# Prompt units of attention behind the QKV products, the samples' preparation within the first five units

**Profile.** One profiled execution on the slowest core, in us unless ns is written; L12 is line 12 of the kernel. 1 busy time (PEld: TensorE's weight loads), 2 busy tenths in 40 slices (PEclk: granted clock), 3 DMA queues, 4 the chain that ended last, 5 costly groups with the idle time before them and its releaser, 6 DMA issues.

```text
span 920.4 us, 12854 instructions
## 1 busy us (share of the span) xinstructions
PE 765.7 (83%) x4895; PEld 476.0 (52%) x4895; DVE 406.2 (44%) x1001; ACT 260.6 (28%) x566; POOL 148.6 (16%) x233
## 2 busy tenths in 40 slices
PE   3899976999999889997813789899999988999740
PEld 2344445858545685554503667644345487555410
DVE  3368695857678551121147657301112162111118
ACT  6020025737011203232122445310024311322113
POOL 1020007100549002333000201000000001323110
PEclk9999996979999799999967889899999979999885
DMA  9462137000432999999879677780131196999946
GB/s 334 153 199 105 51 102 256 21 1 1 160 137 97 333 408 359 410 411 402 309 234 278 157 192 182 198 331 0 48 135 46 68 394 258 405 409 406 397 158 226
DMA packets 75381, 201.81 MB, mean 219 GB/s; under 512 B 14872, under 2 KB 29592, under 8 KB 74264
## 3 DMA queue, kind: packets, MB, share of 16 engines
q1 hardware_dynamic: 58360, 161.77, 49.0%
q0 software_dynamic: 9696, 19.75, 6.1%
q10 hardware_dynamic: 7264, 19.46, 5.8%
HBM read 171.64 MB, written 39.39 MB: 229 GB/s over the span
## 4 chain that ended last, share of the span: by engine, by line
PE 56%; DMA 15%; DVE 15%; ACT 6%; SPq 4%; issue 2%; PEldq 0%; POOL 0%; DVEq 0%; POOLq 0%; PEld 0%; ACTq 0%
PE PSUM L2102 14%; PE PSUM L1905 10%; PE PSUM L1661 8%; PE PSUM L1926 4%; DMA RING<-in_moe_w_up 4%; PE PSUM L1893 3%; DMA RING<-in_attn_w_qkv 3%; PE PSUM L1618 2%; DMA PH<-in_moe_w_up 2%; DVE X L1539 2%; SPq L549 2%; DVE XNT L775 2%; DMA PH<-PH 2%; PE PSUM L1751 2%; PE PSUM L2048 2%
## 5 line engine op out<-in xcount | busy, mean ns | idle before, releaser
L1661 PE MATMUL PSUM<-RING,XNT 128*128 128x512 f32 (+2 forms) x256 | 94.5, 567 | 4.4 <-DMA RING<-in_attn_w_qkv 3.7
L1905 PE MATMUL PSUM<-PH 128*64 128x256 f32 x448 | 85.1, 398 | 8.8 <-DMA PH<-in_moe_w_up 5.5
L2102 PE MATMUL PSUM<-PH,XNT 128*128 128x512 f32 (+1 forms) x220 | 88.1, 593 | 0.3 <-PE PSUM L2102 0.3
L673 POOL DMA_INDIRECT PH<-xn_scratch,PH x32 | 32.6, 1018 | 336.7 <-DVEq L1483 243.7
L1905 PE MATMUL PSUM<-RING,PH 128*64 128x256 f32 x384 | 68.9, 391 | 10.2 <-DMA PH<-in_moe_w_up 5.5
L1618 PE MATMUL PSUM<-ONES,IDENT 128*128 128x128 f32 x348 | 50.0, 315 | 24.7 <-DVEq L1542 24.4
L1514 DVE TENSOR_TENSOR PH<-PH,PSUM 128x128 f32<-128x128 f32 x32 | 9.3, 289 | 135.2 <-ACT PH L996 135.2
L1661 PEld LDWEIGHTS PSUM<-RING,XNT 128*128 128x128 f32 (+1 forms) x256 | 40.3, 177 | 54.1 <-issue 47.7
L1905 PEld LDWEIGHTS PSUM<-PH 128*64 128x64 f32 x448 | 50.7, 144 | 28.1 <-issue 13.7
L1800 PE MATMUL PSUM<-RING,PH 128*128 128x512 f32 (+1 forms) x160 | 63.1, 594 | 0.0
L1618 PEld LDWEIGHTS PSUM<-ONES,IDENT 128*128 128x128 f32 x348 | 48.9, 229 | 25.0 <-DVEq L1542 24.6
(11 more groups left out here) (378 smaller groups left out, 1365.3 us busy)
## 6 DMA issues: line engine op xcount, KB each, us to landing
PH<-in_moe_w_gate SPq DMA_DIRECT2D x28, 512.0 KB, 9.9
PH<-in_moe_w_up SPq DMA_DIRECT2D x28, 512.0 KB, 13.9
RING<-in_moe_w_gate SPq DMA_DIRECT2D x24, 512.0 KB, 11.6
RING<-in_moe_w_up SPq DMA_DIRECT2D x24, 512.0 KB, 16.2
RING<-in_moe_w_down SPq DMA_DIRECT2D x24, 512.0 KB, 13.6
PH<-in_moe_w_down SPq DMA_DIRECT2D x24, 512.0 KB, 14.8
RING<-in_attn_w_qkv SPq DMA_DIRECT2D x4, 1536.0 KB, 18.5
XNT<-in_moe_w_gate SPq DMA_DIRECT2D x12, 512.0 KB, 16.8
```

Source lines behind the costliest of these rows:

```text
L673: pool.indirect_dma_start(out=XG[:, i % 2, :], out_offset=None, in_=xn_d[layer], in_offset=bass.IndirectOffsetOnAxis(ap=IDX[:, i:i + 1], a ...
L1661: last = te.matmul(PSUM[lo:hi, b0 + col // 512, col % 512:col % 512 + n], XT[:, c, t * P:t * P + r], RING[:, c // 2, (c % 2) * QKV + col:( ...
L1905: last = te.matmul(PSUM[m * 64:(m + 1) * 64, 2 + i % 2, 0:2 * FF], XGT[:, i % 2, c, m * 64:(m + 1) * 64], gu[:, :, c, :], start=(c == 0), ...
L2102: last = te.matmul(PSUM[p0:p0 + r, 2 * (i % 2) + w, :], XT[:, c, t * P:t * P + r], slot(SLOT[q])[:, (2 * (c % 3) + w) * 512:(2 * (c % 3) + ...
```

**Old kernel.**

| | before |
|---|---|
| median of 3 runs | 926.14 us (921.26 to 931.64) |
| the profiled execution, its own time | 922.49 us |
| its span | 920.4 us |
| mean granted TensorE clock | 0.916 |
| PE busy | 765.7 us (83%) |
| DVE busy | 406.2 us (44%) |
| ACT busy | 260.6 us (28%) |
| chain that ended last | PE 56%, DMA 15%, DVE 15%, ACT 6%, SyncE's queue 4%, issue 2% |

**Computes.**

```python
q, k, v = split(x @ w_qkv + b_qkv); q, k = rotary(q, pos), rotary(k, pos)
# prompt: 4 blocks of 128 queries, keys of the block and of the one before
# samples: 8 queries each, keys are a cache of 128 rows and the 8 new ones
m = max(max(s), sink)                       # s = q @ k.T / 8, masked
p = exp(s - m)
o = (p / (sum(p) + exp(sink - m))) @ v
y = o @ w_o + b_o
```

**Modification.** The barrier at the end of phase 1 goes: each engine leaves it with a count, and waits for that count only at the end of attention; GpSimd (POOL) waits for the samples' K transposes, the vector blocks and C. The tiles' loop covers the four prompt tiles; of the vector blocks, the seventh moves from behind tile 3 to behind tile 2. The samples' bias stays behind tile 3; their rotation, the transposes of six of the eight K caches, of Q and of K and the copies of them are put into units 0 to 4, through the PSUM banks 4 and 5 that also take the transposed probabilities. Scores and transposed probabilities in SBUF move to the weight ring's fourth slot and the end of its third; the first expert's weights are loaded into another slot, after the samples' K transposes. The two stores of the prompt's last keys and values are issued by ScalarE in unit 0.

```diff
-        SB_ = a.take(2 * 1024).rearrange("p (b n) -> p b n", b=2)
-        PT = a.take(2 * 1024).rearrange("p (b n) -> p b n", b=2)
+        SBPT = RING.rearrange("p k n -> p (k n)")[:, KC * D:KC * D + 4 * 1024].rearrange("p (b n) -> p b n", b=4)
+        SB_, PT = SBPT[:, 0:2], SBPT[:, 2:4]
...
-        ORDER0, ORDER1 = [3, 4, 5, 6, 7, 0, 1, 2, 10, 8, 9, 11], [1, 2, 3, 4, 5, 7, 6, 0, 10, 8, 9, 11]
+        ORDER0, ORDER1 = [5, 4, 3, 6, 7, 0, 1, 2, 10, 8, 9, 11], [1, 2, 3, 4, 5, 7, 6, 0, 10, 8, 9, 11]
...
+                        if layer == 0 and e == 0:
+                            sp.wait_ge(S("k_transposed"), NT)
...
-            end_phase(pool, 1)
+            pool.wait_ge(S("k_transposed"), NT)
+            pool.wait_ge(S("v_ready"), NB)
+            pool.wait_ge(S("c_ready"), 4)
+            pool.sem_inc(phase, 1)
...
+            pool.wait_ge(phase, NENG)
...
+            def kct(i):
+                act.wait_ge(S("ck_transposed"), i + 1)
+                nc.scalar.activation(KCT[:, i, :, :], PSUM[0:64, 4 + i % 2, :].rearrange("p (h k) -> p h k", h=KVH),
+                                     ACT.Copy).then_inc(S("kct_ready"), 1)
+            def sample_copies(i):
+                if i < 3:
+                    kct(2 * i + 2)
+                    kct(2 * i + 3)
+                elif i == 3:
+                    act.wait_ge(S("qk_transposed"), NT)
+                    nc.scalar.activation(QTS.rearrange("p s (h t) -> p h s t", h=NH),
+                                         PSUM[0:64, 4:6, :].rearrange("p b (c s t) -> p (b c) s t", s=NSEQ, t=DSEQ),
+                                         ACT.Copy).then_inc(S("qt_ready"), 1)
+                elif i == 4:
+                    act.wait_ge(S("k_transposed"), NT)
+                    nc.scalar.activation(KTS, PSUM[0:64, 4, 0:256].rearrange("p (c t) -> p c t", t=64),
+                                         ACT.Copy).then_inc(S("kt_ready"), 1)
+            for t in range(4):
                 act.wait_ge(S("qk_transposed"), t + 1)
+                nc.scalar.activation(QT[:, 0:4, t * P:(t + 1) * P], PSUM[:, 6, :].rearrange("p (c t) -> p c t", c=4),
+                                     ACT.Copy)
+                nc.scalar.activation(QT[:, 4:8, t * P:(t + 1) * P], PSUM[:, 7, :].rearrange("p (c t) -> p c t", c=4),
+                                     ACT.Copy).then_inc(S("qt_ready"), 1)
                 if t == 3:
+                    kct(0)
+                    kct(1)
+                act.wait_ge(S("k_transposed"), t + 1)
+                nc.scalar.activation(KT[:, :, t * P:(t + 1) * P], PSUM[:, 6, :].rearrange("p (c t) -> p c t", c=4),
+                                     ACT.Copy).then_inc(S("kt_ready"), 1)
+            leave_phase(act)
-            end_phase(act, 1)
...
                     exps(i + 1)
+                    sample_copies(i)
+                    if i == 0:
+                        act.wait_ge(S("rotated"), 4)
+                        act.dma_start(nk_p[0, 0].rearrange("r h d -> r h d"),
+                                      KD[:, 1, :].rearrange("p (h w d) -> p h w d", h=KVH, w=2)[:, :, 0, :]
+                                      ).then_inc(S("win_out"), 16)
+                        act.dma_start(nv_p[0, 0].rearrange("r h d -> r (h d)"), V[:, 3, :]).then_inc(S("win_out"), 16)
...
+            def biased(t):
...
+            def crossed(t):
...
+            def turned(t):
...
+            for t in range(4):
+                biased(t)
+                crossed(t)
+                turned(t)
                 if t == 0:
                     powers()
-                for k in {0: (0, 1), 1: (2, 3), 2: (4, 5), 3: (6, 7), 4: ()}[t]:
+                for k in {0: (0, 1), 1: (2, 3), 2: (4, 5, 6), 3: (7,)}[t]:
                     v_block(k)
-            end_phase(dve, 1)
-            for b in range(2):
-                dve.wait_ge(S(f"vec_out{b}"), 16 * NB // 2)
+            biased(4)
...
             scale_mask(0)
+            crossed(4)
             for i in range(NU):
...
+                if i == 0:
+                    turned(4)
+                    leave_phase(dve)
+                    for b in range(2):
+                        dve.wait_ge(S(f"vec_out{b}"), 16 * NB // 2)
...
+            def ck_turned(i):
+                if i == 0:
+                    pe.wait_ge(S("qkv_done"), NT)
+                    pe.wait_ge(S("qkv_read"), 4)
+                    pe.wait_ge(S("ck_in"), 16)
+                if i >= 2:
+                    pe.wait_ge(S("kct_ready"), i - 1)
+                for h in range(KVH):
+                    last = te.transpose(PSUM[0:64, 4 + i % 2, h * P:(h + 1) * P], CK[:, i, h * 64:(h + 1) * 64], IDENT[:, :])
+                last.then_inc(S("ck_transposed"), 1)
...
+                if t == 0:
+                    continue
+                tt = t - 1
+                pe.wait_ge(S("rotated"), tt + 1)
+                if tt == 0:
+                    pe.wait_ge(S("c_ready"), 4)
+                if tt:
+                    pe.wait_ge(S("kt_ready"), tt)
+                for c in range(KC):
+                    last = te.transpose(PSUM[:, 6 + c // 4, (c % 4) * P:(c % 4 + 1) * P],
+                                        QO[:, tt % 2, c * P:(c + 1) * P], IDENT[:, :])
+                last.then_inc(S("qk_transposed"), 1)
+                if tt == 3:
+                    ck_turned(0)
+                    ck_turned(1)
+                pe.wait_ge(S("qt_ready"), tt + 1)
+                for h in range(KVH):
+                    last = te.transpose(PSUM[:, 6, h * P:(h + 1) * P], KD[:, tt % 2, h * P:(h + 1) * P], IDENT[:, :])
+                last.then_inc(S("k_transposed"), 1)
+            def sample_turned(i):
+                if i > 4:
+                    return
+                pe.wait_ge(S("pt_ready_dve"), i + 1)
+                pe.wait_ge(S("pt_ready_act"), i + 1)
+                if i < 3:
+                    ck_turned(2 * i + 2)
+                    ck_turned(2 * i + 3)
+                elif i == 3:
+                    pe.wait_ge(S("rotated"), NT)
+                    pe.wait_ge(S("kct_ready"), NSEQ)
+                    for h in range(NH):
+                        last = te.transpose(PSUM[0:64, 4 + h // 8, (h % 8) * 64:(h % 8 + 1) * 64],
+                                            QO[0:64, 0, h * 64:(h + 1) * 64], IDENT[0:64, 0:64])
+                    last.then_inc(S("qk_transposed"), 1)
+                else:
+                    pe.wait_ge(S("qt_ready"), NT)
+                    for h in range(KVH):
+                        last = te.transpose(PSUM[0:64, 4, h * 64:(h + 1) * 64],
+                                            KD[0:64, 0, h * P:h * P + 64], IDENT[0:64, 0:64])
+                    last.then_inc(S("k_transposed"), 1)
+            def samples_copied(i):
+                if i < 4:
+                    pe.wait_ge(S("kct_ready"), 2 * i + 2)
+                elif i == 4:
+                    pe.wait_ge(S("qt_ready"), NT)
+                elif i == 5:
+                    pe.wait_ge(S("kt_ready"), NT)
+            leave_phase(pe)
-            end_phase(pe, 1)
...
+            pe.wait_ge(S("qkv_read"), NT)
+            pe.wait_ge(S("kt_ready"), 3)
             scores(0)
             scores(1)
-            pe.wait_ge(S("kct_ready"), NSEQ)
+            pe.wait_ge(S("kt_ready"), 4)
...
+                samples_copied(i)
                 p_transpose(i)
                 if i:
                     pv(i - 1)
+                sample_turned(i)
...
```

More of the change, by code:

```diff
@@ L888, in _ @@
                 ins.then_inc(S("c_ready"), 1)
[L890 to L895, removed]
-                act.wait_ge(S("qk_transposed"), t + 1)
[L897 to L911, removed]
-                if t == 3:
[L913 to L917, removed]
@@ L966, in _ @@
             act.wait_ge(S("ot_ready"), len(TURNED))
+            act.wait_ge(phase, NENG)
             leave_phase(act)
@@ L1219, in _ @@
             dve.wait_ge(S("att_in"), 16 * 5)
-            for t in range(NT):
+            def biased(t):
                 r = ROWS[t]
@@ L1234, in _ @@
                     ch(ve.tensor_tensor(V[lo, t, :], PSUM[hi, b0 + 2, 256:512], BQKV[hi, 1280:1536], ALU.add))
+                ta = TA[0:r, :].rearrange("p (h w d) -> p h w d", w=2, d=32)
                 q4 = QR[0:r, :].rearrange("p (h w d) -> p h w d", w=2, d=32)
                 cos = CS[0:r, t, 0:32].unsqueeze(1).unsqueeze(1)
+                ve.tensor_tensor(ta, q4, bc(cos, [r, 20, 2, 32]), ALU.mult).then_inc(S("qkv_read"), 1)
+            def crossed(t):
+                r = ROWS[t]
+                q4 = QR[0:r, :].rearrange("p (h w d) -> p h w d", w=2, d=32)
                 sin = CS[0:r, t, 32:64].unsqueeze(1)
+                tb = TB[0:r, :].rearrange("p (h w d) -> p h w d", w=2, d=32)
+                ve.tensor_tensor(tb[:, :, 0, :], q4[:, :, 1, :], bc(sin, [r, 20, 32]), ALU.mult)
+                ch(ve.tensor_tensor(tb[:, :, 1, :], q4[:, :, 0, :], bc(sin, [r, 20, 32]), ALU.mult))
+            def turned(t):
```

(6 more changed lines are left out.)

**Outcome.** The kernel now needs 1.2% less time.

| | before | after |
|---|---|---|
| median | 923.70 us (917.91 to 931.64, 4 runs) | 912.92 us (910.04 to 914.55, 4 runs) |
| the profiled execution, its own time | 922.49 us | 913.19 us |
| its span | 920.4 us | 911.4 us |
| mean granted TensorE clock | 0.916 | 0.922 |

The ratio is 0.988, with a 95% interval from 0.984 to 0.992: 10.8 us less by the medians, where 4 us were forecast. The page of the kernel after has this for its 40 slices, now of 22.8 us; attention begins in slice 5.

The account below looks back on a forecast made before the run. No engine was taken as full; a chain across VectorE, TensorE and ScalarE set the end. First scores 9.7 us earlier less 5.8 us of moved work gave about 4 us: 926 - 4 = 922 us, range 914 to 930.

Parts of the forecast that it names:

- VectorE's idle 7.28 us takes one vector block of 4.6 us: Before tile 3, VectorE's gap takes a block; samples' bias starts at 128.9 us, first scores near 133 instead of 142.69.
- The moved work adds 5.8 us: In attention's units: copies of caches, Q and K plus two stores add 3.7 + 1.0 + 0.4 + 0.7 = 5.8 us.
- The three pairs of copies: In three units, a pair of cache copies on ScalarE, 1.07 us each with some 0.15 us hand-over; 3.7 us together.
- the other preparation: In two units, the samples' Q copy of 1.02 us and the K copy, put at 0.4 us, on ScalarE.
- The two stores: In the first unit, two window stores issued by ScalarE add perhaps 0.7 us.
- The rest of the samples' rotation hid: In the units, the rest of the samples' rotation on VectorE should hide behind exponentials; no cost was added.
- Attention ends 9.7 - 5.8, about 4 us, earlier: At attention's end: 9.7 us of earlier first scores less 5.8 us of moved work leaves about 4 us.
- The premise that no engine is full here: Where the change acts no engine is full; a chain across DVE, PE and ACT sets the end.
- The gain passes through to the end: Behind attention, expert loads, W blocks and projection wait for its end, so 4 us should pass through: 922 us.
- GpSimd's later preparation did hide in attention: GpSimd's preparation starts later but has the remaining attention to hide in; no cost was added.
- The strongest rival: Five units each pay the PE-ScalarE-PE round trip and delayed masks, 12 us against 9.7: 928 us; no own chance given.

**Why the prediction was wrong.**

The change was forecast to bring 4 us, as 9.7 us of earlier start less 5.8 us of moved work; it brought 10.8 us (923.70 to 912.92 us). **The main cause is that attention's first scores start 9.9 us earlier, counted from VectorE's bias of the last prompt tile (tile 3), and that the units, with the samples' preparation now inside them, still take no longer than before: 27.6 against 28.2 us up to the samples' first scores, which TensorE issues behind those of the eighth unit.** The moved work was not free: it cost 4.2 us at equal clock, which a first unit shorter by 2.75 us and 2.0 us less lost to TensorE's half clock made up for. With the preparation put ahead of the first scores again and the rest of the change kept, the first scores came 3.7 us earlier than in the kernel before, not 9.9, and the kernel took 919.77 us, a ratio of 0.9943 (0.991 to 0.9977) instead of 0.988 (0.984 to 0.992). By the middles about half of the gain is the move into the units and half the rest of the change; what the barrier's removal brought by itself is not shown.

- *VectorE's idle 7.28 us takes one vector block of 4.6 us, the samples' bias starts at 128.9 us, the first scores near 133 us.* Right: 2.67 us of idle time were left, 128.81 and 132.65 us. The block moved alone, in the old order, brought the first scores only 1.8 us forward, since TensorE then still had the caches ahead of the samples' Q.
- *The moved work adds 5.8 us.* Somewhat high. With spare products in TensorE's waits, which held it at 2.4 GHz in both kernels, the way from the first transposes of probabilities to the samples' scores took 18.5 us without the moved work and 22.7 with it: 4.2 us. The three pairs of copies cost 3.2 us of the 3.7 forecast, the other preparation 1.0 of 1.4. The two stores, put at 0.7 us, cost nothing: ScalarE waited 1.34 us for TensorE right behind them. The rest of the samples' rotation hid, as forecast: the second and third unit's masks were done on VectorE at 137.82 and 141.97 us, and ScalarE came to their exponentials at 138.21 and 142.57.
- *Attention ends 9.7 - 5.8, about 4 us, earlier.* **This is the step that failed.** It took the units' own time for a constant and only added to it: up to the samples' scores the gain was 10.5 us. Of the 6.6 us that were missed, 2.75 are the first unit, 2.0 the clock, 1.6 the moved work's smaller price and 0.2 the start. With spare products on both sides the samples' scores came 8.5 us earlier after tile 3's bias (52.3 to 43.8 us): 9.9 us of start, 2.75 us of a shorter first unit (6.90 to 4.15 us from the first scores to the first transposes of probabilities), less 4.2 us. In the first unit of the kernel before, a load of ScalarE's exponential table, 1.28 us, stood behind the mask, and a tiny VectorE operation took 1.09 instead of 0.16 us beside a GpSimd product; with the spare products two such operations took 0.57 and 1.10 us, so that load and operations together make 2.6 of the 2.75 us. In the kernel after the load runs at 132.72 us, ahead of the mask, and GpSimd's work starts only at 155.61 us.
- *What was not in the sum: TensorE's clock.* Without spare products the gain up to the samples' scores was 10.5 us, 2.0 us more. The kernel before spent 17.1 us of its first units at 1.2 GHz, the kernel after 6.8. The premise that no engine is full here failed with it: from 154 to 158 us, at 1.2 GHz, TensorE of the kernel before was busy 4.00 of 4.00 us. The clock also decides what the first unit's waits are worth: with both the table load and the GpSimd products taken out of the first unit of the kernel before, its first transposes came 2.3 us earlier, but with 20.5 us at half clock TensorE set the pace, and the time didn't change (ratio 0.9999). It isn't a sum of independent terms.
- *The gain passes through to the end.* Right: 11.0 us at the output projection, 11.3 us at the experts' first transposes, 10.8 us in the medians, 9.0 us in the two profiled spans. GpSimd's later preparation did hide in attention: it ended at 178.6 us, and though it slowed the seventh unit's mask in the same way (two operations of 1.11 and 1.10 us), the way from the sixth unit's transposes to the seventh's took 4.5 us in both kernels.
- *The strongest rival, 2.4 us in each of five units, 12 us in all.* It was nowhere near: 4.2 us at full clock.

The Trainium skill, "SBUF — State Buffer", section "SBUF: two separate sides", says that a VectorE operation with two inputs in SBUF and a GpSimd operation that reads SBUF exclude each other for their whole length. The slowed operation has two such inputs, and 1.09 us beside a GpSimd product of 1.06 us, against 0.16 us for the next unit's, agrees with it. The Trainium skill, "ScalarE: Activation LUTs", section "What ACT_TABLE_LOAD costs", gives about 1283 ns for the load; the 1.28 us of every trace here agree.

What stays open is why half clock lasted 6.8 us in the kernel after and 13.6 to 20.5 us in the kernels whose clock fell in the same place. Each has one trace, and with the caches' transposes and copies left out of the units the kernel after had 17.1 us of it, too; whether the transposes bring the clock back was not tried. The two ratios of the kernel after with and without spare products, 0.992 and 0.988, overlap in their intervals, so the 2.0 us of the clock are those of single traces, as are the 2.75 us of the first unit. The mean clocks of whole executions point the same way, 0.920 to 0.926 in four of the kernel after and 0.908 to 0.919 in thirty of the kernel before, but do not say where in the run.

**What to carry to other kernels.**

When work moves out of a serial stretch into a loop, the loop's rows in the profile before are not a constant to add to: look at what its first turns wait for (a table load, a GpSimd neighbour, the granted clock) and ask which of that the new order takes along. Compare prices only at the same granted clock, by spare products in TensorE's waits if need be; and expect that a wait taken out of the other engines may be worth nothing while TensorE at half clock sets the pace. Slack on one engine pays only if the engines behind it are ready to follow: the same vector block brought the first scores 1.8 us forward alone and was part of 9.9 us with the order behind it changed.

**What was not expected of the hardware.**

- Less work on TensorE went with slower units, in one trace of each kernel: with six caches' transposes and copies left out of the kernel after, the fourth unit's transposes came 0.7 us later after tile 3's bias. From 142 to 160 us TensorE was busy 17.78 of 18 us, at a mean clock of 0.68, and rose to 2.4 GHz only near 153 us.
- A VectorE operation on 4 elements a partition took 1.07 to 1.11 us instead of 0.16 beside GpSimd products of 1.05 to 1.07 us. In the kernel after, and with the preparation put first, two in a row did, also one with a single tensor as input.
- A second spell at 1.2 GHz, among the last units, lasted 10.2 us in both kernels of this change, 17.0 in two of the others, and was absent in three; it makes single traces differ by several us behind the samples' units.
